# Where the shared expert, the residual and the final sum of a mixture-of-experts layer are computed in a one-core decoder layer kernel

## What was changed

One of the four shared groups that ran in the loop is computed ahead of it, between the search for the slots and the turning of the first rows; the other three run after pairs 8, 10 and 12. The shared down-projection weights are loaded ahead of the loop. In the loop, after pairs 16 to 25, TensorE computes for one tile and one half of the columns at a time the shared down-projection plus ALPHA * h (`base`), and VectorE copies it to the residual buffer; h is no longer read back from memory. The separate last stage is gone. The low four ranks of the tiles are read while the last two pairs are worked on, the high four after the last scatter. Both are laid out with two ranks of 64 tokens on the 128 partitions, and TensorE adds them with a stacked identity of 64 columns (`fold`). The samples' ranks are read with one transfer. VectorE and ScalarE then do the layer norm tile by tile, in the order 0, 1, 2, samples, 3, with three large VectorE operations in place of separate ones.

The core of the diff (bookkeeping of semaphores and offsets left out):

```diff
-EARLY_GROUPS = ((0, 0, 3), (0, 1, 7))
+O_LOW = ((O_HT, O_HT + PART), (O_WEXP[0], O_WEXP[0] + PART), (O_WEXP[1], O_WEXP[1] + PART),
+         (O_WEXP[0] + 2 * PART, O_WEXP[1] + 2 * PART))
+O_HIGH = ((O_WEXP[2], O_WEXP[2] + PART), (O_WEXP[3], O_WEXP[3] + PART), (O_WEXP[2] + 2 * PART, O_WEXP[3] + 2 * PART), (O_XG, O_XTE))
+LAST = (0, 1, 2, NTT - 1, 3)
+EARLY_GROUPS = ((0, 0, 3), (0, 1, 7), (0, 2, 6))
...
 def sync(sp):
...
+        sp.wait_ge(s_oh, 1)
+        sp.dma_start(w2s, io["w_s2"][0].rearrange("(k p) n -> p k n", p=P)).then_inc(sem("shared_down_loaded"), 16)
...
-        for i, (c0, n) in enumerate(TILES[:-1]):
-            sp.dma_start(res[:, i, :], io["h_rows"][c0:c0 + n, :]).then_inc(sem("h_rows_back"), 16)
-        for t in range(TS):
-            sp.dma_start(res[t:BS * TS:TS, NTT - 1, :], io["h_rows"][SEQ + 1 + t:NT:SB, :]).then_inc(sem("h_rows_back"), 16)
-        sp.dma_start(w2s, io["w_s2"][0].rearrange("(k p) n -> p k n", p=P)).then_inc(sem("shared_down_loaded"), 16)
+        def ranks(i, place, first, s):
+            for a in range(2):
+                t0 = TILES[i][0] + a * HD
+                sp.dma_start(m.arena[:, place[i][a]:place[i][a] + PART],
+                             routed[t0:t0 + HD, first:first + 4, :].rearrange("t (x k) d -> x t (k d)", x=2)).then_inc(s[i], 16)
+        def low(i):
+            ranks(i, O_LOW, 0, s_low)
+
+        def high(i):
+            ranks(i, O_HIGH, 4, s_high)
+
+        sp.wait_ge(s_base, 2 * NTT + 17)
+        sp.wait_ge(s_out[1], (16 * NP // 2) * count)
+        low(0)
+        sp.wait_ge(s_xt, NP * count)
+        low(1)
+        low(2)
+        sp.wait_ge(s_out[0], (16 * NP // 2) * count + 16)
+        low(3)
+        sp.wait_ge(s_out[1], (16 * NP // 2) * count + 16)
+        for i in range(3):
+            high(i)
+        sp.wait_ge(s_xt, NP * count + 1)
+        sp.dma_start(spart, io["routed_rows"][SEQ * TOPK:NT * TOPK].rearrange("(b y k) d -> b y (k d)", b=BS, k=2)[:, 4:4 * SB])              .then_inc(sem("sample_ranks_loaded"), 16)
+        sp.wait_ge(s_in[1], (16 * NP // 2) * count + 16)
+        high(3)
...
 def tensor(pe):
+        def base(t, h):
+            n, cols = RES_ROWS[t], slice(t * P, (t + 1) * P)
+            bank = m.ps[7][0:n, :]
+            for j in range(2):
+                pe.matmul(bank, sact[:, j, cols] if n == P else ssam[:, j, :], w2s[:, j, h * 512:(h + 1) * 512],
+                          start=(j == 0), stop=False)
+            for k in range(4):
+                mm = pe.matmul(bank[:, k * P:(k + 1) * P], hT[:, 4 * h + k, cols] if n == P else hsam[:, 4 * h + k, :], alpha,
+                               start=False, stop=(k == 3))
+            mm.then_inc(s_bp, 1)
+
+        def fold(i, place, s):
+            high = place is O_HIGH
+            pe.wait_ge(s[i], 32)
+            for h in range(2):
+                for k in range(2):
+                    for a in range(2):
+                        part = m.at(place[i][a], PART)
+                        mm = pe.matmul(final_bank(i, h)[a * HD:(a + 1) * HD, :], m.fold[:, :],
+                                       part[:, k * D + h * 512:k * D + (h + 1) * 512],
+                                       start=(not high and k == 0), stop=(high and k == 1))
+            if high:
+                mm.then_inc(s_all, 1)
...
         find_slots(1, 1, 1)
+        pe.wait_ge(s_rc, NTT)
+        shared(0, 2)
+        shared(1, 2)
         count = rounds(pe)
...
-                    if v == 0:
-                        with pe.If((NP // 2) * r + i < 3):
-                            shared_late(1, i * THIRD, i + 2)
-                    else:
-                        with pe.If((NP // 2) * r + i < 4):
-                            with pe.If(i > 2):
-                                shared_late(0, 2 * THIRD, 5)
+                    with pe.If((NP // 2) * r + i < 13):
+                        if v == 0:
+                            with pe.If(i < 7):
+                                with pe.If(i > 3):
+                                    shared_late(i)
+                        with pe.If(i > 7):
+                            pe.wait_ge(s_base, 2 * i + (v + 1))
+                            for t in range(NTT):
+                                with pe.If(i < 9 + t):
+                                    with pe.If(i > 7 + t):
+                                        base(t, v)
+
+        pe.wait_ge(s_ya, NP * count + 1)
+        for i in range(NTT - 1):
+            fold(i, O_LOW, s_low)
+        for i in range(3):
+            fold(i, O_HIGH, s_high)
+        pe.wait_ge(s_fmean, 1)
+        pe.wait_ge(sem("sample_ranks_loaded"), 16)
+        for h in range(2):
+            for k in range(2):
+                mm = pe.matmul(final_bank(NTT - 1, h)[0:BS * TS, :], fold32,
+                               spart[:, k * D + h * 512:k * D + (h + 1) * 512], start=(k == 0), stop=(k == 1))
+        mm.then_inc(s_all, 1)
+        fold(3, O_HIGH, s_high)
...
 def vector(dve):
+                        with dve.If(i > 3):
+                            dve.wait_ge(s_bp, 4 * i + (u + 1))
+                            dve.tensor_copy(m.arena[:, ds(2 * D * i + (O_RES - 8 * D + 512 * u), 512)], m.ps[7][:, :])\
+                               .then_inc(s_base, 1)
...
+        def final_mean(g, i):
+            n, st, zi = RES_ROWS[i], fstats[0:RES_ROWS[i], i, :], res[0:RES_ROWS[i], i, :]
+            dve.wait_ge(s_all, g + 1)
+            for h in range(2):
+                cols = slice(h * 512, (h + 1) * 512)
+                dve.scalar_tensor_tensor(out=zi[:, cols], in0=zi[:, cols], scalar=1.0, in1=final_bank(i, h)[0:n, :],
+                                         op0=ALU.mult, op1=ALU.add, accum_out=st[:, h:h + 1])
+            dve.drain()
+            dve.tensor_tensor(st[:, 2:3], st[:, 0:1], st[:, 1:2], ALU.add)
+            dve.drain()
+            dve.tensor_scalar(st[:, 3:4], st[:, 2:3], -1.0 / D, None, ALU.mult).then_inc(s_fmean, 1)
+
+        def final_norm(g, i):
+            n, st, zi = RES_ROWS[i], fstats[0:RES_ROWS[i], i, :], res[0:RES_ROWS[i], i, :]
+            dve.wait_ge(s_fsq, g + 1)
+            dve.tensor_scalar(st[:, 5:6], st[:, 4:5], 1.0 / D, LN_EPS, ALU.mult, ALU.add).then_inc(s_fvar, 1)
+            dve.scalar_tensor_tensor(out=zi, in0=zi, scalar=st[:, 3:4], in1=lnp[0:n, 0, :], op0=ALU.add, op1=ALU.mult)
+            dve.wait_ge(s_fdev, g + 1)
+            dve.reciprocal(st[:, 7:8], st[:, 6:7])
+            dve.drain()
+            dve.scalar_tensor_tensor(out=zi, in0=zi, scalar=st[:, 7:8], in1=lnp[0:n, 1, :], op0=ALU.mult, op1=ALU.add)\
+               .then_inc(s_y_out, 1)
+
+        for g, i in enumerate(LAST):
+            final_mean(g, i)
+            final_norm(g, i)
...
-def stage_combine(nc, m, io):
...
-STAGES = (stage_load, stage_front, stage_wkv_to_experts, stage_combine)
+STAGES = (stage_load, stage_front, stage_wkv_to_experts)
```

More of the change, by code:

```diff
@@ L1679 @@
 O_W2S = O_RES + NTT * D
-assert O_W2S + 2 * D <= O_PLACE
+O_ALPHA = O_W2S + 2 * D
+O_FOLD32 = O_ALPHA + P
+assert O_FOLD32 + BS * TS <= O_PLACE
+O_HSAM = O_SSIL
+assert O_HSAM + KD * BS * TS <= O_YG
+O_CSTAT, O_CJUNK = O_PLACE, O_INFO
+PART = 2 * D
+O_LOW = ((O_HT, O_HT + PART), (O_WEXP[0], O_WEXP[0] + PART), (O_WEXP[1], O_WEXP[1] + PART),
+         (O_WEXP[0] + 2 * PART, O_WEXP[1] + 2 * PART))
+O_HIGH = ((O_WEXP[2], O_WEXP[2] + PART), (O_WEXP[3], O_WEXP[3] + PART), (O_WEXP[2] + 2 * PART, O_WEXP[3] + 2 * PART), (O_XG, O_XTE))
+O_SPART = O_W2S
+assert O_HT + 2 * PART <= O_INFO
+RES_ROWS = [P] * (NTT - 1) + [BS * TS]
+LAST = (0, 1, 2, NTT - 1, 3)
 ABSENT = 4096.0
@@ L1723, in mix_programs @@
     s_rounds = sem("rounds_known")
+    res, w2s, spart = m.at(O_RES, NTT, D), m.at(O_W2S, 2, D), m.at(O_SPART, PART)
+    alpha, fold32, hsam = m.at(O_ALPHA, P), m.at(O_FOLD32, BS * TS), m.at(O_HSAM, KD, BS * TS)
+    fstats, fjunk = m.at(O_CSTAT, NTT, 8), m.at(O_CJUNK, D)
+    s_bp, s_base = sem("base_product"), sem("base_copied")
+    s_low = [sem(f"low_ranks_loaded_{i}") for i in range(NTT - 1)]
+    s_high = [sem(f"high_ranks_loaded_{i}") for i in range(NTT - 1)]
+    s_all, s_fmean, s_fsq = sem("ranks_added"), sem("final_mean"), sem("final_squares")
+    s_fvar, s_fdev, s_y_out = sem("final_variance"), sem("final_deviation"), sem("final_rows")
     S = SLOTS
@@ L1730, in z_bank, with final_bank @@
         return m.ps[2 * (i % 2) + h][at:at + n, :]
+    def final_bank(i, h):
+        return m.ps[2 * (i % 4) + h]
     def rounds(eng):
@@ L1766, in sync @@
                     load(r, NP - 2 + v, v, 2 * v)
-        res, w2s = m.at(O_RES, NTT, D), m.at(O_W2S, 2, D)
-        for i, (c0, n) in enumerate(TILES[:-1]):
-            sp.dma_start(res[:, i, :], io["h_rows"][c0:c0 + n, :]).then_inc(sem("h_rows_back"), 16)
-        for t in range(TS):
-            sp.dma_start(res[t:BS * TS:TS, NTT - 1, :], io["h_rows"][SEQ + 1 + t:NT:SB, :]).then_inc(sem("h_rows_back"), 16)
```

(142 more changed lines are left out.)

2 lines of the change are left out of this document (1 added, 1 removed).

## What the kernel has to compute

```python
scores = sigmoid(xt @ w_router)                       # 128 experts, top 8 per token
y_e = (silu(xb @ w_e1[e]) * (xb @ w_e3[e])) @ w_e2[e] # D 1024, expert width 256, f32
routed = sum over a token's 8 experts of gate * y_e
shared = (silu(xt @ w_s1) * (xt @ w_s3)) @ w_s2       # width 256
y = layer_norm(ALPHA * h + shared + routed, ln2_g, ln2_b)
```

## Baseline

| what | value |
|---|---|
| time, median of 3 (lowest, highest) | 2015.7 us (2013.69, 2016.78) |
| profiled execution: its own time, its span | 2011.83 us, 2010.1 us |
| TensorE busy share of the span | 89% |
| VectorE, ScalarE, GpSimd busy share | 31%, 20%, 18% |
| 1200 to 1600 us: DMA share, rate; TensorE busy | 1.00, 408 GB/s; 344.91 of 400 us |
| 1920 to 1930 us: DMA share | 0.58 |
| 1930 to 1940 us: DMA share, rate | 0.13, 47 GB/s |
| 1950 to 1980 us: DMA rate in each 10 us | 424, 428, 433 GB/s |
| 870 to 875 us, 875 to 880 us: granted TensorE clock | 0.66, 1.00 |
| 895 to 900 us: DMA share | 0.77 |
| chain of waits at the end | starts at 1941.36 us with the read of the first ranks, then TensorE to 1999.47 us; last VectorE operation ends at 2007.74 us |

### Its profile

How to read it: one execution, slowest core, us unless ns; L and a number is a source line. 1 busy time by engine, 2 the same in 40 slices (tenths; PEclk the granted TensorE clock), 3 DMA queues, 4 the chain that set the end, 5 groups by cost and what they waited for, 6 DMA issues and landing times. The chain is left out here.

```text
span 2010.1 us, 29270 instructions
## 1 busy us (share of the span) xinstructions
PE 1785.3 (89%) x10614; PEld 1052.4 (52%) x10614; DVE 632.4 (31%) x1516; ACT 392.4 (20%) x918; POOL 363.7 (18%) x529
## 2 busy tenths in 40 slices
PE   8999996889999999989988979888888888888877
PEld 6857765877778885555433333333333333333332
DVE  1387755774204312521111111111111111111127
ACT  0115544442120101311111111111111111111103
POOL 1000001888870000011111111111111111111100
PEclk8999998999999999999998989989898989989998
DMA  4443312011243434369999999999999999999976
GB/s 118 146 139 105 105 32 48 3 34 27 56 147 87 126 89 179 139 258 418 422 420 417 412 418 398 421 413 402 410 398 408 408 410 405 397 412 409 408 287 254
DMA packets 160782, 532.04 MB, mean 265 GB/s; under 512 B 22061, under 2 KB 88927, under 8 KB 110205
## 3 DMA queue, kind: packets, MB, share of 16 engines
q1 hardware_dynamic: 138971, 488.63, 61.8%
q0 software_dynamic: 20640, 41.23, 5.5%
q10 hardware_dynamic: 1098, 1.18, 0.2%
HBM read 522.52 MB, written 41.42 MB: 281 GB/s over the span
## 5 line engine op out<-in xcount | busy, mean ns | idle before, releaser
L1937 PE MATMUL bank<-arena 128*64 128x512 f32 x2048 | 511.9, 658 | 141.2 <-DMA arena<-in_w_e 139.8
L1937 PEld LDWEIGHTS bank<-arena 128*64 128x64 f32 x2048 | 158.9, 151 | 489.9 <-issue 488.4
L1955 PE MATMUL bank<-arena 128*64 128x512 f32 x1024 | 233.8, 599 | 0.0
L2177 DVE TENSOR_TENSOR arena<-bank,arena 128x256 f32<-128x256 f32 x64 | 27.2, 425 | 579.6 <-ACT arena L2022 579.6
L1805 POOL DMA_INDIRECT arena<-h_rows,index x66 | 67.1, 1017 | 776.0 <-DVE index L2051 715.3
L1425 PE MATMUL bank<-arena 128*128 128x276 f32 x768 | 184.7, 399 | 7.3 <-ACT arena L1527 3.1
L1425 PEld LDWEIGHTS bank<-arena 128*128 128x128 f32 x768 | 146.4, 191 | 41.7 <-ACT arena L1527 3.5
L1201 PE MATMUL bank<-arena 64*64 64x64 f32 (+2 forms) x2816 | 125.2, 244 | 28.8 <-DVE arena L1314 14.3
L2022 ACT ACTIVATE arena<-bank 128x256 f32<-128x256 f32 x64 | 24.7, 386 | 605.1 <-PE bank L1937 605.1
L1201 PEld LDWEIGHTS bank<-arena 64*64 64x64 f32 x2816 | 110.7, 140 | 35.2 <-DVE arena L1314 15.5
L1955 PEld LDWEIGHTS bank<-arena 128*64 128x64 f32 x1024 | 67.8, 136 | 110.9 <-issue 109.7
(11 more groups left out here) (333 smaller groups left out, 1842.8 us busy)
## 6 DMA issues: line engine op xcount, KB each, us to landing
arena<-in_w_e SPq DMA_DIRECT2D x384, 1024.0 KB
arena<-in_w_in SPq DMA_DIRECT2D x50, 512.0 KB, 4.2
arena<-routed_rows SPq DMA_DIRECT2D x8, 2048.0 KB, 23.4
arena<-in_w_mem_kv SPq DMA_DIRECT2D x4, 1024.0 KB, 5.8
arena<-in_cache_mem_k SPq DMA_DIRECT2D x8, 512.0 KB, 4.6
arena<-in_cache_mem_v SPq DMA_DIRECT2D x8, 512.0 KB, 5.8
arena<-in_w_out SPq DMA_DIRECT2D x2, 2048.0 KB, 12.3
arena<-in_w_s SPq DMA_DIRECT2D x3, 1024.0 KB, 10.5
```

What stands on the lines that cost most here:

```text
L1937: mm = pe.matmul(p_gu[t * S:(t + 1) * S, :], xt[:, v, c, t * S:(t + 1) * S], w13[2 * v + t][:, :, c, :], start=(c == 0), stop=(c == KD - 1))
L1955: mm = pe.matmul(p_y[h][t * S:(t + 1) * S, :], hidT[:, j, t * S:(t + 1) * S], w2[2 * v + t][:, j, h * 512:(h + 1) * 512], start=(j == 0), ...
```

## Forecast, written ahead of the run

Weight loads bound the expert loop, and the tail is a serial 70 us, mostly TensorE adding ranks. Terms -3 + 1.5 - 21.7 = -23 take 2015.7 to 1992.5 us, 8 in 10 between 1984 and 2001.

## Timing with the edit

The kernel now needs 12.5% more time.

The changed kernel takes 2266.46 us (median of 4, 2256.98 to 2268.33) against 2014.7 us for the kernel before (2009.72 to 2016.78): a ratio of 1.1245, 95% interval 1.1224 to 1.1265. The forecast was 1992.5 us. The profiled execution took 2267.2 us, with a span of 2265.5 us.

The account below looks back on a forecast made before the run.

Parts of the forecast that it names:

- Loop start: Before the expert loop: first loads start about 2 us sooner at full clock, and a 1 us DMA gap goes: -3 us.
- Loop: Expert loop: three groups and ten bases of about 2.3 us each nearly fit 2.4 us slack per pair: +1.5 us.
- Tail: After the last scatter: early low folds, then VectorE and ScalarE bound it, ending at 1988.4 against 2010.1: -21.7 us.
- The layer norm's pace: Tail: VectorE and ScalarE take 6.2 us per tile, 31 us for five, ending at 1986 before the output.
- The rival on record: Loop and tail: unusable slack, delayed loads and scatters stuck behind early reads give 2038 us; chance of slower 0.03.

## Afterwards

### Why the prediction was wrong

**The main cause.** The changed kernel is 252 us slower because its rank reads have a dimension of two (the rank pairs) outermost. Each 1 MB read then runs on 2 of the 16 DMA engines: a DMA share of 0.13, 53 GB/s, with exactly two packets under way for 136 of 140 us. A tile's low or high four ranks, two such reads, take 39.3 us, and there are eight of these, where reads of the same bytes with the tokens outermost ran at 424 to 433 GB/s in the kernel before. With the order of the two dimensions turned round in these reads, and the fold matrix with them, the changed kernel takes 1995.75 us, faster than before by a ratio of 0.9918 (0.9895 to 0.9941). With two rank pairs outermost in the reads of the kernel before, and nothing else changed, that kernel takes 2290.58 us in its one run, instead of 2012.76. With four ranks outermost in place of two, the changed kernel takes 2103.94 us, one run too, at a share of 0.26 and 105 GB/s. From two to four the rate goes in proportion to the outermost dimension.

The Trainium skill has the rule for the number of engines in "DMA: Bandwidth & Descriptors", section "Why a DMA increments its semaphore by 16 and not by 1": it is the largest one up to 16 that divides the slowest dimension above 1 of both access patterns. By that rule two and four outermost give two and four engines, and the trace agrees, with 0.13 and 0.26 of 16 engines (2.1 and 4.2).

**Loop start, forecast -3 us.** A shared group moved ahead of the loop was to fill TensorE's wait for the first gathered rows, so that the turning and the first product run at full clock (2 us), and a gap in the weight loads behind the first pair was to close, as no group runs there any more (1 us). The mechanism held: of the wait of 4.87 us 0.59 were left, the granted clock from 865 to 885 us was 1.00, and turning and first product fell from 1.97 and 8.45 us to 1.16 and 7.09. From the output projection's start to the first product's end the kernel gained 1.35 us of the forecast 2; the gathered rows were there 4.7 us after their issue instead of 3.6. The gap closed too (DMA share 0.77 from 895 to 900 us before, 1.02 after), but its 1 us did not show in the length of the changed kernel's loop.

**Loop, forecast +1.5 us.** The ten pieces of residual and shared down-projection (`base`) and the three shared groups were to fit into TensorE's waits for weights. Right in kind: these waits fell from 132.6 to 107.5 us between 1000 and 1900 us, and the loop took 1043.45 us against 1043.17, and 1041.6 and 1040.2 us in the kernels with the reads repaired. One thing the forecast did not count. The added work was 46 us, and the waits gave only 25 of it. Another 14 us came from the products with w1 and w3, which ran at a higher granted clock while the waits were filled (0.96 instead of 0.92 from 1000 to 1400 us, 629 ns instead of 669).

**Tail, forecast -21.7 us.** This is the step that failed. The low ranks were to be read and added beside the last scatter, and VectorE and ScalarE were to set the pace from then on. For that the prediction let the high reads take 22 us (9.4 MB at 428 GB/s) and end before VectorE needed them, and it took that rate from the old reads, of 128 tokens on 128 partitions. The new reads have another form, and the rate was not theirs: low and high ones took 39.3 us per 2 MB at 53 GB/s, TensorE waited 28 to 35 us for each of its eight folds, and last product and tail took 339 us instead of 88. Bytes over the rate of the kernel before is a price for the old form only.

A second, smaller part of the form counts as well. When each read was split into two of 64 tokens on 64 neighbouring partitions, all 16 engines were busy (share 1.01 to 1.03) and the rate was still only 215 to 231 GB/s; the kernel took 2028.15 us. With the token outermost on all 128 partitions, or with 128 tokens x 2 ranks, the same 8 KB pieces came at about 424 GB/s, and a packet took 0.309 us in place of 0.604. That the split reads are of 512 KB is not the reason, as reads of that size with four ranks outermost gave the usual 26 GB/s per engine. The Trainium skill says in "SBUF — State Buffer", section "Door 1: The DMA port swizzle", that partitions 0 to 63 reach 8 of 16 ports, and gives some 218 GB/s as the limit for them. By that rule the split reads run at half rate, and the trace comes close, with 215 to 231 GB/s.

The samples' read, with the 8 samples outermost, is a smaller case of its own: with 16 outermost in its place the repaired kernel went from 1995.75 to 1988.4 us, and its last product and tail from 76.6 to 70.6 us. The DMA share was near 1 with either order, at 141 to 225 GB/s for 13 us with the first and 205 to 238 GB/s for 8 us with the second; why the transfers are slow there stays open. It is not the outputs: their packets begin only at 1969.3 us, as the first stretch ends, and at 1967.2 us, after the second.

**What the tail was worth once the reads were good.** In the kernel with both repairs (the token outermost in the ranks' reads, 16 outermost in the samples') the last product and the tail take 70.6 us against 88.0 before, -17.4 us of the forecast -21.7. The forecast had the last scatter land 3 us later than before, at about 1943 us, for the early reads beside it. From its issue to the release of its waiter it took 9.0 us in the changed kernel and 8.2 us in the repaired ones, against 3.35 us before, so that it is 5 us and not 3. That could be read from the kernel before: its 47 scatters between 1000 and 1800 us, with the weight reads queued, took 7.8 to 8.9 us from issue to landing, and only the last one, with little else moving, 3.35. The layer norm's pace of 6.2 us per tile was about right: five tiles went from 1953.02 to 1982.19 us, 5.8 us each. The whole repaired kernel, at 1988.4 us, lies 4 us under the forecast of 1992.5, although its tail saved 4 us less than forecast. That is partly luck. The code ahead of the change, which varied by 8 us between runs (766.97 to 775.24 us), was 2.9 us shorter in its profiled run than in that of the kernel before, and the loop 3.0 us, where the forecast had it longer.

**The rival on record.** The prediction's way to a slower end was 2038 us, by work in the loop that delays the weight loads and scatters stuck behind the early reads. The first did not occur, and of the second only the 5 us were seen. The slow end came by a way it didn't name.

### What to carry to other kernels

When a transfer gets a new form, look at which dimension stands outermost before taking a rate from the old one: here 2 gave 53 GB/s, 4 gave 105, and 64 or 128 over all 128 partitions about 424. The DMA share tells the two faults apart: 0.13 at a low rate means idle engines, 1.0 at half the rate meant here that a read reached too few partitions at a time. A rearrangement that is free for the sums (which of two dimensions comes first on the partitions, with a matrix that follows) was worth 271 us here.

### What the runs showed of the hardware that was not expected

- A read of 1 MB on two engines takes 19.65 us, and the other fourteen stay idle through some 300 us of such reads, one behind the other in the queue.
- 64 neighbouring partitions at a time take 215 to 231 GB/s with all engines busy, and a packet of 8 KB takes 0.604 us instead of 0.309; two such transfers that follow one another in the same queue do not add up to the full rate.
- The last scatter, issued while reads were queued, released its waiter 8.2 to 9.0 us after its issue instead of 3.35 us, even when those reads kept only two engines busy (9.0 us at a share of 0.13). Beside the reads with four ranks outermost it was 7.5 us, and beside the split reads 11.4.
- With 46 us of work put into TensorE's waits between 1000 and 1400 us the granted clock there was 0.96 instead of 0.92, and the products beside it took 14 us less.
